# First tiles of more operands at 128 of a 256-byte line, mixers' four first tiles ended two by two, product ahead of subtraction in two tiles of each FFN

**Trace summary.** The page is one execution under the profiler, slowest core; times in us unless marked ns, Lnnn a source line. Parts: engine busy times, 40 slices in busy tenths (PEclk is TensorE's granted clock), DMA queues, the critical chain, the costliest instruction groups (busy, mean ns, idle before and its releaser), DMA issues.

```text
span 1749.3 us, 29615 instructions
## 1 busy us (share of the span) xinstructions
PE 1682.3 (96%) x10924; PEld 1067.5 (61%) x10925; DVE 966.3 (55%) x1664; ACT 516.6 (30%) x799; POOL 812.8 (46%) x477
## 2 busy tenths in 40 slices
PE   8999998999999999999999999999999999999997
PEld 8999996889899988898333333332333333333333
DVE  6777664577787757866444444343434344345443
ACT  6444444656644454474100000000000010000001
POOL 0000011000000048574677777777777768777770
PEclk9999999999999999999999999999999999999999
DMA  9767633326376735249899999999999999999996
GB/s 374 284 256 292 249 121 126 116 100 250 120 290 252 244 145 188 107 147 395 347 429 429 428 429 428 429 428 429 428 429 428 429 428 429 427 430 427 429 426 274
DMA packets 56433, 560.47 MB, mean 320 GB/s; under 512 B 6352, under 2 KB 7504, under 8 KB 14544
## 3 DMA queue, kind: packets, MB, share of 16 engines
q1 hardware_dynamic: 55680, 559.11, 78.8%
q10 hardware_dynamic: 688, 0.47, 0.1%
HBM read 558.50 MB, written 1.05 MB: 320 GB/s over the span
## 4 chain that ended last, share of the span: by engine, by line
PE 51%; DMA 29%; DVE 5%; POOL 5%; ACT 4%; issue 4%; POOLq 1%; SPq 0%; DVEq 0%; ACTq 0%
DMA stage_norms<-w_exp_in 18%; PE bank L859 10%; PE bank L861 10%; PE bank L860 10%; DMA stage_norms<-w_exp_out 9%; PE bank L1507 8%; PE bank L1606 4%; POOL ring L2119 4%; DVE bank L2184 2%; DMA ring<-w_exp_in 1%; PE bank L1485 1%; ACT w_hi L1676 1%; DMA ring<-stream 1%; PE bank L986 1%; PE bank L837 1%
## 5 line engine op out<-in xcount | busy, mean ns | idle before, releaser
L1507 PE MATMUL bank<-ring,arena 128*64 128x512 f32 x2112 | 475.8, 597 | 26.3 <-POOL ring L2119 26.2
L1507 PEld LDWEIGHTS bank<-ring,arena 128*64 128x64 f32 x2112 | 141.6, 136 | 318.0 <-issue 221.6
L2099 POOL TENSOR_TENSOR w_lo<-ring,w_hi 128x512 fp32r<-128x512 f32 x104 | 135.3, 1337 | 370.4 <-ACT w_hi L1676 370.4
L1676 ACT ACTIVATE w_hi<-ring 128x2048 fp32r<-128x2048 f32 (+1 forms) x122 | 222.7, 1826 | 85.1 <-PE bank L859 80.7
L2203 DVE TENSOR_TENSOR w_lo<-ring,w_hi 128x2048 fp32r<-128x2048 f32 x90 | 205.7, 2286 | 66.7 <-ACT w_hi L1676 66.6
L1606 PE MATMUL bank<-ring,arena 128*64 128x512 f32 x1056 | 232.2, 592 | 0.2 <-ACT arena L2053 0.2
L2184 DVE SCALAR_TENSOR_TENSOR res<-bank,small,res 128x256 f32<-128x256 f32 x280 | 116.0, 473 | 206.3 <-PE bank L1526 194.8
L859 PE MATMUL bank<-xs_hi,w_hi 128*128 128x256 f32 x736 | 207.4, 282 | 7.5 <-DVE xs_lo L2184 2.8
L860 PE MATMUL bank<-xs_lo,w_hi 128*128 128x256 f32 x736 | 204.8, 278 | 0.0
L861 PE MATMUL bank<-xs_hi,w_lo 128*128 128x256 f32 x736 | 204.8, 278 | 0.0
L2119 POOL COPY ring<-stage_own 128x2048 f32<-128x2048 f32 x90 | 167.9, 1894 | 56.7 <-PE bank L1507 20.9
(11 more groups left out here) (445 smaller groups left out, 3137.0 us busy)
## 6 DMA issues: line engine op xcount, KB each, us to landing
ring<-stream SPq DMA_DIRECT2D x119, 1024.0 KB, 5.6
stage_own<-w_exp_in SPq DMA_DIRECT2D x30, 2048.0 KB, 15.4
stage_conv<-w_exp_in SPq DMA_DIRECT2D x30, 2048.0 KB, 15.4
stage_gates<-w_exp_in SPq DMA_DIRECT2D x29, 2048.0 KB, 15.4
stage_norms<-w_exp_in SPq DMA_DIRECT2D x29, 2048.0 KB, 15.4
stage_gates<-w_exp_out SPq DMA_DIRECT2D x15, 2048.0 KB, 15.4
stage_norms<-w_exp_out SPq DMA_DIRECT2D x15, 2048.0 KB, 15.4
stage_own<-w_exp_out SPq DMA_DIRECT2D x15, 2048.0 KB, 15.4
```

Of the source, the lines that this page charges most:

```text
L1507: last = mm(bank[2 + gu][pr, :], xT[:, k % 4, k // 4, :], ring[:, k, c0:c0 + 512], start=False, stop=(k == KD - 1), tile_position=pos)
L1676: last = A(w_hi[:, BUF[p], part * n:part * n + n], ring[:, p % RING, part * n:part * n + n], ACT.Copy)
L2099: nc.gpsimd.tensor_tensor(w_lo[:, BUF[p], c:c + REST_COLS], ring[:, p % RING, c:c + REST_COLS], w_hi[:, BUF[p], c:c + REST_COLS].bitcast(f32),
```

**Timings so far.**

| what | value |
|---|---|
| time, median of 3 runs (range) | 1753.57 us (1752.56 to 1755.85) |
| span of the profiled execution | 1749.3 us |
| PE busy | 1682.3 us, 96% |
| DVE busy | 966.3 us, 55% |
| ACT busy | 516.6 us, 30% |
| FFN 1, mixer 1 | about 0 to 208 us, 208 to 434 us |
| FFN 2, mixer 2 | about 434 to 624 us, 624 to 814 us |
| longest idle of PE in 450 to 490 us | 1.70 us, ended by L2329 |

**Computes.**

```python
def swiglu(h, w_gate, w_up, w_down):
    return (jax.nn.silu(h @ w_gate) * (h @ w_up)) @ w_down
...
# first_block
f = swiglu(rmsnorm(h, ffn1_pre_g[l]), ffn1_w_gate[l], ffn1_w_up[l], ffn1_w_down[l])
h = h + 0.5 * rmsnorm(f, ffn1_post_g[l])
m = hybrid_mixer(rmsnorm(h, mix_pre_g[l]), ...)
h = h + rmsnorm(m, mix_post_g[l])
f = swiglu(rmsnorm(h, ffn2_pre_g[l]), ffn2_w_gate[l], ffn2_w_up[l], ffn2_w_down[l])
h = h + 0.5 * rmsnorm(f, ffn2_post_g[l])
...
# second_block
h = rms_norm(x, norm1_g[l]) * (1.0 + sc1) + sh1
z = h @ w_in[l]
...
x = x + g1 * (mixed @ w_out[l])
h2 = rms_norm(x, norm2_g[l]) * (1.0 + sc2) + sh2
x = x + g2 * moe_ffn(h2, ...)
```

**Modification.** The operands of FFN 2's up and gate products and of the mixers' output product (`xs`), of FFN 2's down product (`hs`), of mixer 1's attention output (`y_sb`) and of mixer 2's (`o`) get the layout of the class `Tiles`: tile 0 starts at 128 bytes behind a 256-byte line, the others at 64. Before, all started at 64. In `four_tiles`, k = 0 to 3 go to all four output tiles as before; then k = 4 to 7 go to tiles 0 and 1, and after that k = 4 to 7 to tiles 2 and 3. In both FFNs, VectorE does `hidden(j)` ahead of `rest(at + j + 2)` for j = 2 and 3.

```diff
@@ -263,9 +263,8 @@
                 p, k, columns = at
                 return self.first[p, columns] if k == 0 else self.rest[p, k - 1, columns]
 
-        xs_hi, xs_hi_at = at_place("xs_hi", [P, KD, SEQ], f32r, over=to_line(nrm_at))
-        xs_lo, xs_lo_at = at_place("xs_lo", [P, KD, SEQ], f32r, over=xs_hi_at + KD * SEQ * 4)
-        assert xs_lo_at + KD * SEQ * 4 <= sq_at + KD * TOK * 4
+        xs_hi = Tiles("xs_hi", KD, SEQ, nrm_at, nrm_at + KD * TOK * 4)
+        xs_lo = Tiles("xs_lo", KD, SEQ, sq_at, sq_at + KD * TOK * 4)
         ROW = 320
         f1_hi = Tiles("f1_hi", KD, TOK, nrm_at, row=ROW)
         f1_lo_near = Tiles("f1_lo", 5, TOK, f1_hi.end, sq_at + KD * TOK * 4, row=ROW)
@@ -277,9 +276,8 @@
         def f1_lo(k):
 
             return f1_lo_near[:, k, 0:TOK] if k < 5 else f1_lo_far[:, k - 5, :]
-        hs_hi, hs_hi_at = at_place("hs_hi", [P, NF, SEQ], f32r, over=to_line(arena_at))
-        hs_lo, hs_lo_at = at_place("hs_lo", [P, NF, SEQ], f32r, over=hs_hi_at + NF * SEQ * 4)
-        assert hs_lo_at + NF * SEQ * 4 <= arena_at + 2 * NF * TOK * 4
+        hs_hi = Tiles("hs_hi", NF, SEQ, arena_at, arena_at + NF * TOK * 4)
+        hs_lo = Tiles("hs_lo", NF, SEQ, arena_at + NF * TOK * 4, arena_at + 2 * NF * TOK * 4)
 
         def split_input(k, lo, hi, all_tokens, n=None):
 
@@ -397,9 +395,9 @@
         turned = arena[:, a.at - 1024:a.at].rearrange("p (a b) -> p a b", a=4)
         k_meta = a.take(4, 64)
         x_meta = arena[:, a.at:a.at + KD * META].rearrange("p (a b) -> p a b", a=KD)
-        y_hi, y_lo = [at_place(f"y_sb_{n}", [P, 4, SEQ], f32r, over=to_line(own_at) + i * 4096)[0]
-                      for i, n in enumerate(("hi", "lo"))]
-        beside_y = Area(own, 2048 + (to_line(own_at) - own_at) // 4)
+        y_hi = Tiles("y_sb_hi", 4, SEQ, own_at)
+        y_lo = Tiles("y_sb_lo", 4, SEQ, y_hi.end)
+        beside_y = Area(own, (y_lo.end - own_at) // 4)
         t_a = beside_y.take(2, 384)
         t_a_meta = beside_y.take(256)
         mtmp = beside_y.take(2, SEQ)
@@ -447,12 +445,12 @@
         x_out2 = graw2[:, 0:8, :]
         sq_n2 = graw2[:, 8:16, :]
 
-        o_hi, o_hi_at = at_place("o_hi", [P, 8, SEQ], f32r, over=to_line(arena_at + a.at * 4))
+        o_hi = Tiles("o_hi", 8, SEQ, arena_at + a.at * 4)
         over_q2 = arena_at + (CT * (SEQ + CONV_K - 1) + 6 * SEQ) * 4
-        o_lo, _ = at_place("o_lo", [P, 8, SEQ], f32r, over=to_line(over_q2 - 255))
+        o_lo = Tiles("o_lo", 8, SEQ, over_q2)
         sq_ln = conv_s
         conv_acc = [bank[3][:, m % 2 * SEQ:m % 2 * SEQ + SEQ] for m in range(CT)]
-        masks_at = (o_hi_at - arena_at) // 4 + 8 * SEQ
+        masks_at = (o_hi.end - arena_at) // 4
         ident_b, causal_b = (at_place(f"mask_{n}", [P, P], bf16, over=arena_at + (masks_at + i * P // 2) * 4)[0]
                              for i, n in enumerate(("ident", "causal")))
         assert masks_at + P <= BIAS_AT and CT == 4
@@ -1013,13 +1011,16 @@
                 p = cur.b // BLK
                 for q in (p, p + 1):
                     pe.wait_ge(lower_sem, (order[q] + 1) * per)
-                for k in range(KD):
+                together = [(k, range(4)) for k in range(KD // 2)]
+                in_turn = [(k, pair) for pair in ((0, 1), (2, 3)) for k in range(KD // 2, KD)]
+                for k, tiles in together + in_turn:
                     x = split_x_first(n, k, lo, hi)
-                    for i, out_ in enumerate(outs):
+                    for i in tiles:
+                        out_ = outs[i]
                         c = (i % 2 * KD + k) * P
                         b = BUF[p + i // 2]
                         begin, last = three(out_, w_hi[:, b, c:c + P], w_lo[:, b, c:c + P], *x, k == 0, k == KD - 1)
-                        if (k, i) in ((0, 0), (KD - 1, 2)):
+                        if (k, i) in ((0, 0), (KD // 2, 2)):
                             begin.then_inc(freed, 1)
                         if k == KD - 1 and i in signals:
                             last.then_inc(proj, 1)
@@ -2337,9 +2338,12 @@
 
                 for j in range(NF):
                     scale_gate(j)
-                    if j > 1:
+                    hidden_first = j in (2, 3)
+                    if j > 1 and not hidden_first:
                         rest(at + j + 2)
                     hidden(j)
+                    if hidden_first:
+                        rest(at + j + 2)
                     n = j if f == 0 else ADA_FIRST + j - ADA_LATE
                     if n in (0, ADA_FIRST):
                         dve.wait_ge(c_silu, f + 1)
```

**Outcome.** New time over old: 1.0026, so close to no change.

The changed kernel takes 1758.39 us (median of 14 runs, 1756.89 to 1760.54). In the same comparison the kernel before takes 1753.78 us (14 runs, 1752.05 to 1756.79). The ratio is 1.0026, 95% interval 1.0019 to 1.0033, so the change costs 4.6 us by the medians. The profiled execution took 1760.46 us, with a span of 1758.4 us at a mean granted clock of 0.994; that of before had 1749.3 us at 0.996.

The account below looks back on a forecast made before the run. TensorE is nearly always busy in the dense stages, so the change matters where its starts move. Mixer 1 1.5 + mixer 2 0.3 + FFNs 1.0 - layout 0.5 = 2.3 us slower: 1755.9 us, range 1752.2 to 1758.3.

Parts of the forecast that it names:

- the first part of the mechanism: FFNs' tile 4: VectorE idles 0.5 us for the Silu, then does product and subtraction, to about 466.2; the releaser becomes the subtraction.
- 0.5 us lost in each FFN, 1.0 together: FFNs, tile 4: TensorE's start, released by the subtraction instead of the product, comes 0.5 us later; the fourth tile has slack.
- Mixer 1: the delay: Mixer 1's four first tiles: second pair's four inputs take 3.06 us more, next tile begins at 228.1 instead of 226.53, 1.5 lost.
- Mixer 2: Mixer 2's four first tiles: same order, but TensorE waits afterwards for an evacuation that begins a little sooner; 0 to 0.5 us lost.
- The layout: Alignment: first tiles at 128 take 284 ns against 288; three matmuls in some 100 sums give 1.2 us gain, counted as 0.5.
- The strongest way to end not slower: Layout shortens matmuls by the whole 1.2 us and a later TensorE wait absorbs mixer 1's lost time, giving 1753.4 us.

**Why the prediction was wrong.**

The prediction was 1755.9 us (1752.2 to 1758.3), 2.3 slower; measured were 1758.39, 4.6 slower. The direction was right, the size was half of the measured one, and the time lies just above the range.

**Main cause: the product ahead of the subtraction in the FFNs' third and fourth tile.** With only this put back to the old order, the changed kernel is 1.9 us slower than the kernel before instead of 4.6: it costs 2.7 us (as an estimate from the intervals of the two ratios, 0.6 to 4.7). Alone in the kernel before it costs 2.8 us by the medians, 1.9 without three runs of eight that took 1763 us and more at no lower clock. With this order and the new layout, but the mixers' order put back, the kernel is 6.1 us slower (interval 3.7 to 8.6), where the layout alone adds 1.2 us at most: the FFNs' order costs over 2 us there. The prediction had the first part of the mechanism: TensorE's fifth tile needs both the product and the subtraction; turned round, VectorE idles for the Silu (0.48 us) and then does both, so the start only changes its releaser and comes later. It put 0.5 us on each FFN. Measured from the gate scaling to TensorE's start it is 3.04 us before and 3.71 after in FFN 1, and 3.00 and 3.66 in FFN 2: 0.67 and 0.66 us, 1.3 together. The kernel with this order alone has the same 3.71 and 3.66.

**The step that failed is the term "0.5 us lost in each FFN, 1.0 together", which stopped at the end of the wait.** The wait was 1.29 us in FFN 1 and 1.70 in FFN 2 before, and 1.99 and 2.33 after. Behind both, the trace of the changed kernel shows a granted clock of 0.72 over 6 us, where the kernel before has 1.00: part of it went at 1.2 instead of 2.4 GHz. In FFN 1 that is 29 matmuls instead of 43 in the same 6 us of the kernel that has this order alone and kept the full clock. Some 2 of these 14 are its start 0.24 us later; the other 12, at 0.124 us each (5.95 us for 48 in the kernel before), are 1.5 us. In FFN 2 it is 38 in 6 us instead of 52, at 0.113 us 1.6 us. A wait that was 0.6 to 0.7 us longer thus cost 2.2 us when the clock fell.

It doesn't fall in every execution: the kernel with this order alone had waits of 1.83 and 2.16 us and kept the full clock behind them in its profiled run. Nor does it fall there alone: the kernel before has half clock from 439.2 us, behind a wait of 1.98 us, and from 702.0 us, at the end of one of 2.55, and in the changed kernel the second of these is gone. What counts is the mean granted clock over all timed runs. It is 0.9943 for the whole change (14 runs, 0.993 to 0.996) and 0.9958 with only this order put back (11 runs, 0.995 to 0.997); with the mixers' order put back it is 0.9936, against 0.9963 for the kernel before beside it. For this order alone it is 0.9953 against 0.9957, which isn't clear of the spread (0.993 to 0.998). So it is shown that the order lowers the mean clock together with the new layout, and not shown that it does so without it. The 0.0015 between 0.9943 and 0.9958 are 2.6 us of 1757, at most, where TensorE is busy throughout. With the 1.3 us of waiting that is 3.9 us at most, above the 2.7 of the medians and inside their 0.6 to 4.7: how the cost divides between wait and clock is known only that roughly.

The Trainium skill, page "TensorE: Matmul & The Clock Gate", section "Why this matters for your kernels", advises against idle gaps between bursts of matmuls in mid-kernel that are longer than any of these, because they bring the slower clock back. By that rule the longer wait would have cost its own length alone. The trace of the changed kernel differs, with 0.72 behind waits of 1.99 and 2.33 us, and the measurement decides.

**Mixer 1: the delay was right.** The last input can only be used by one pair at once, and the second pair's four input tiles remain behind it; predicted were 1.5 us. The run with this order in mixer 1 alone took 13.88 us from the first matmul to the fifth tile against 12.23, 1.65 more. Its time is 0.6 us above by the medians, and by the ratio 0.14% (interval 0.04 to 0.24%, which is 0.7 to 4.2 us), so what is left of the delay at the kernel's end is known less well. The change without the FFNs' order, where mixer 1 is the largest part left, is 1.9 us slower.

**Mixer 2: right.** 0 to 0.5 us were predicted, since TensorE would wait there anyway. With the order in mixer 2 alone the time is the same (ratio 0.9992, 0.9980 to 1.0005): the waits for inputs grew by 1.55 us, an evacuation wait of 1.35 vanished and another shrank by 0.66.

**The layout: no gain, a small loss in FFN 2.** The prediction took durations of 284 ns against 288 in FFN 1 as a gain of 4 ns a matmul and counted 0.5 us. These compare tile 0 with the other tiles of FFN 1, whose layout the change leaves alone, and only in the first of the three products. In the second, tile 0 has a median of 296 ns against 285 and 288 of the others in the kernel before, and in the third all have 287. A matmul's duration in the trace also overlaps the next one; what counts is how many fit in a stretch where TensorE is never idle. In FFN 2 these were 703 in 80 us with the new layout alone against 708 before, 0.7% slower, and from the fifth tile's start to the end of FFN 2 it took 0.86 us longer. In the time of the whole kernel the layout alone made no difference (ratio 0.9999, 0.9990 to 1.0007). This term, 0.5 us off, and the FFNs' 1.7 us (2.7 against 1.0) are nearly all of the 2.3 us that the prediction missed.

**The strongest way to end not slower** was that the layout would gain 1.2 us and a later wait would take back mixer 1's delay. Neither came: the layout gained nothing, and of mixer 1's 1.65 us, 1.52 were still there at FFN 2's start in the kernel with that order alone.

**What stays open.** The four parts alone sum to 2.8 + 0.6 - 0.8 - 0.8 = 1.8 us by the medians, the whole is 4.6, and layout and FFNs' order without the mixers' are 6.1 (5 runs). Both profiled kernels that combine the FFNs' order with the layout had the slow stretch behind both starts, and the one without the layout had none; the mean clocks point the same way. Whether the layout makes the stretch likelier, for instance by shifting when it falls, or whether that was chance, no run here shows.

**What to carry to other kernels.**

When a consumer waits for two results of one engine, swapping them gains nothing; if the new first one has to wait for a third engine, the swap costs that idle time, which the old order had hidden. Price a longer TensorE wait in mid-kernel at its own length and, with a chance, at a slow-clock stretch behind it, and judge that by the mean clock over many runs. One trace may miss a stretch, or show one at the changed place while another has gone elsewhere: list them all, in both kernels. When the inputs of a first group arrive one by one, the work left behind the last input is what counts: take all outputs input by input, unless a wait follows that absorbs the rest.

**What the runs showed of the hardware.**

- Behind idle gaps of 1.89 to 2.33 us TensorE's granted clock averaged 0.72 over 6 us in the profiled executions of two kernels. Behind gaps of 1.83 and 2.16 us in another it stayed at 1.00, and so it did behind the 1.29 and 1.70 us of the kernel before.
- The same gap doesn't always have the same outcome. Behind the gap of 1.98 us at the start of FFN 2 the clock was 0.50 for 3.4 us in the kernel before, and behind the same gap (1.99 and 1.98 us) it stayed at 1.00 with the FFNs' order alone and with only that order put back. The idle gap of 2.23 us in mixer 1's attention was followed by half clock in four of the eight profiled kernels.
- With another place of the moving operand in SBUF, fp32r matmuls of 256 columns followed each other less densely: 708 or 709 in 80 us with all tiles at 64 bytes behind a 256-byte line (four kernels), 703 or 704 with the first at 128 and the operands' distances changed with it (four kernels). Three products on a first tile at 128 took 0.35 us against 0.34.
- By the Trainium skill's page "TensorE: Matmul & The Clock Gate", section "Back-to-back issue gap", the isolated gap at full clock would be 109 ns for 256 columns (an estimate from its formula); the traces here have 80 us / 708 = 113.0 ns and 80 us / 703 = 113.8 ns, so it lies a few per cent under both, and the measurement decides.
